# A hybrid attention / delta-rule block on 8 cores: the first modulation weights are loaded and summed by quarters of the model dimension instead of halves, and VectorE alone sums them

## Chip, cores and metric

The kernel runs on the 8 cores of one Trainium2 chip, one program on each. The time is the device time of the slowest core in microseconds. All cores run the same instructions: each computes everything that needs all 512 positions (the two head groups) and keeps only its own 64 positions for the output projection and the channel mixer.

## The reference, cut to what matters here

```python
cond = jax.nn.silu(c)                                   # (1, 2048)
mod = jnp.einsum("bd,de->be", cond, w_ada[l]) + b_ada[l]     # 2048 -> 6 * 2048
sh_m, sc_m, ga_m, sh_f, sc_f, ga_f = jnp.split(mod, 6, axis=-1)
h = modulate(rms_norm(x, norm_mix_pre[l]), sh_m, sc_m)  # h * (1 + scale) + shift
proj = jnp.einsum("btd,de->bte", h, w_in)               # (512, 2048) x (2048, 7192)
...
```

Everything is fp32. `w_ada` is 2048 x 12288: its columns are six groups of 2048, of which the first two (shift and scale of the mixer) are needed before anything can be projected. `x` is 512 x 2048. The product `h @ w_in` contracts over the 2048 model columns, which the kernel holds as 16 blocks of 128 (`k` = 0 to 15).

## The kernel before

**Phase A** is the start of the program: it reads `x`, the shift and scale columns of `w_ada` and the first six loads of `w_in`, and ends when the first six units of the projection (four k units and two v units of the delta-rule heads, and the narrow gate columns called fab) have been accumulated. A "load" is 1 MB of weights in one SBUF slot; slots 0 to 2 are `raw`, 3 to 6 `raw_early`, 7 to 10 the tiles `kv`, which hold `x` first and come free when `x` has been transposed (`xt_done`). SyncE issues the loads in the order of `MIX_LOADS`, each after a wait for the instruction that released its slot, so a load whose slot isn't free holds back all behind it.

**Modulation.** 32 loads `("ada", n)` hold the first 4096 columns of `w_ada`. VectorE multiplies each 128-row block by the condition and adds it to a running tile of 128 partitions (`ada`, one operation for the first block, then `scalar_tensor_tensor`); TensorE then sums over the partitions with a matmul against ones for every 128 columns (`ada_sums`), VectorE adds the bias (`ada_take`) and makes the scale (`mix_scale`). For the last quarter of the rows of each group TensorE does the product itself, with `cond` as the moving column (`ada_cols`: 128 matmuls in all of 128x128 against one column), so VectorE has 24 of the 32 loads. The groups of columns are: scale of columns 0 to 1023 (8 loads), shift of the same (8 loads), then scale and shift of columns 1024 to 1535 (4 and 4), then of 1536 to 2047 (4 and 4).

**Projection.** When shift and scale of some columns are there, ScalarE scales a block of the transposed, normalised `x` (`h_high`, tile xnT), VectorE adds the shift (`shift`), ScalarE rounds it (x_hi) and GpSimd takes the rest (x_lo). Weights are split likewise: `hi` on ScalarE (w_hi), `lo` on VectorE (w_lo). A half load is a "part"; `first_part` multiplies a part, with three matmuls of 512 columns for each pair of operands. Phase A has 12 parts and 336 such matmuls: 3 for each of 7 banks and 16 blocks. The first half of the blocks (parts 0 to 5, 168 matmuls) needs the first 16 ada loads, a quarter more the next 8, the last quarter the last 8.

After part 11 TensorE goes on with the stream of units (`feature_unit`, L544 to L548), and VectorE begins the convolutions (L1696) as soon as the k banks are complete.

Of the kernel before, what the change touches and what calls it, by code (L numbers as in the profile page):

```python
# [21 lines left out]
P = 128  # L22
# [65 lines left out]
ADA_GROUPS = [(4, 2), (0, 2), (6, 1), (2, 1), (7, 1), (3, 1)] + [(sl, 2) for sl in range(8, 24, 2)]  # L88
N_FIRST = 6
ADA_LOADS = [(g, r) for g, (_, ns) in enumerate(ADA_GROUPS) for r in range(4 * ns)]  # L90
ADA_END = [sum(4 * ns for _, ns in ADA_GROUPS[:g + 1]) for g in range(len(ADA_GROUPS))]
N_ADA0 = ADA_END[N_FIRST - 1]

# [12 lines left out]
N_KV_SLOTS_FROM, N_PHASE_A = 16, len(MIX_LOADS)  # L106
# [14 lines left out]
MIX_SLOT = []  # L121
for _at in range(len(MIX_LOADS)):
    if _at < N_KV_SLOTS_FROM:
        MIX_SLOT.append(_at % (N_RAW + N_EARLY))
    elif _at <= MIX_AT["w", 5]:
        MIX_SLOT.append((2, 7, 8, 9, 10, 0, 1)[(_at - N_KV_SLOTS_FROM) % 7])
    elif _at < N_PHASE_A:
        MIX_SLOT.append((1, 2, 7, 8, 9, 10)[(_at - MIX_AT["w", 5] - 1) % 6])
    else:
        _free = (0, 1, 2, 10) if _at < N_KV_SLOT_END else (0, 1, 2)  # L130
        MIX_SLOT.append(min(_free, key=lambda s: max(a for a in range(_at) if MIX_SLOT[a] == s)))

A_PARTS = [(0, 0), (0, 1), (1, 0), (1, 1), (2, 0), (2, 1), (3, 0), (3, 1), (5, 0), (4, 0), (4, 1), (5, 1)]
A_BLOCKS = [(0, 1), (2, 3), (4, 5), (6, 7), (0, 1, 2, 3), (4, 5, 6, 7),
            (8, 9), (10, 11), (8, 9, 10, 11), (12, 13), (14, 15), (12, 13, 14, 15)]


def part_of(part):

    return A_PARTS[part] if part < 2 * N_A else (part // 2, part % 2)  # L140

# [13 lines left out]
def on_pe(n):  # L155

    g, r = ADA_LOADS[n]
    return g < N_FIRST and r >= 3 * ADA_GROUPS[g][1]


def ada_ops(n):

    return sum(4 // ADA_GROUPS[ADA_LOADS[m][0]][1] for m in range(n) if not on_pe(m))


def ada_full(n):

    return sum(end <= n for end in ADA_END)


# [29 lines left out]
def build(nc, I, consts, tmask, out):  # L200
# [5 lines left out]
    with ctx:  # L206
# [312 lines left out]
        def _(pe):  # L519
# [77 lines left out]
            def ada_cols(g):  # L597

                ns = ADA_GROUPS[g][1]
                if g:  # L600
                    pe.wait_ge(S["ada_taken"], g)
# [1604 lines left out]
```

## Time and profile before

| | |
|---|---|
| median of 3 runs | 1408.88 us (1408.79 to 1413.66) |
| profiled execution, its own time | 1422.6 us |
| its span on the slowest core (core 6) | 1420.8 us |
| spans of the 8 cores | 1394.8 to 1420.8 us |
| busy: TensorE, VectorE, ScalarE, GpSimd | 85%, 71%, 48%, 16% of the span |
| read from HBM by a core | 325.3 MB, mean 229 GB/s |

The span is the time between the first and the last instruction of a core; 1.8 us of the profiled time lie around it. Busy shares are means over stages of different kinds, so the stage that the change touches has to be read by itself, in the timeline.

### The profile page before, as it was taken

What the parts mean: (1) busy time and instruction counts of PE and PEld (TensorE: products, weight loads), DVE (VectorE), ACT (ScalarE), POOL (GpSimd) and SP (SyncE); (2) the same over time, 40 slices, a digit from 0 to 9 for tenths busy, and PEclk for the clock granted to TensorE, in tenths of its full rate; (3) what the DMA queues carried; (4) which work ended last, traced back from release to release, by engine and by line L of the source; (5) the groups of instructions that cost most, each with busy time, mean ns of one, the idle gap of its engine ahead of it and who ended that gap; (6) DMA issues with size and microseconds to landing.
All of it is one profiled execution on the core that took longest, in us unless ns stands there. A gap on an engine that the chain in (4) does not pass through costs nothing. (4 is left out here: it accounts for less than half of the span.)

```text
span 1420.8 us, 15104 instructions; the slowest of 8 cores (1394.8 to 1420.8 us)
## 1 busy us (share of the span) xinstructions
PE 1201.4 (85%) x5694; PEld 904.6 (64%) x5694; DVE 1015.1 (71%) x1337; ACT 686.0 (48%) x867; POOL 232.0 (16%) x154
## 2 busy tenths in 40 slices
PE   0679989889888886988998887986999989898986
PEld 0667777767767674877786675754555655555553
DVE  0529457866786666577657667586789898989797
ACT  4323215636343544522233123475677776677766
POOL 2003100021312120233221000000022111222110
PEclk9658879999999998999999888997888888889898
DMA  9982835555464636455747897589999999999980
GB/s 242 309 277 81 271 114 178 149 161 180 132 186 143 207 120 184 126 178 185 216 142 217 270 289 237 196 261 316 328 332 333 336 328 336 331 337 329 334 298 15
DMA packets 144648, 326.85 MB, mean 230 GB/s; under 512 B 5586, under 2 KB 61058, under 8 KB 138366
## 3 DMA queue, kind: packets, MB, share of 16 engines
q1 hardware_dynamic: 141952, 316.06, 68.7%
q0 software_dynamic: 2016, 5.60, 2.3%
q10 hardware_dynamic: 608, 4.23, 0.9%
q8 instruction: 45, 0.74, 0.2%
q14 instruction: 27, 0.22, 0.0%
HBM read 325.31 MB, written 0.56 MB: 229 GB/s over the span
## 5 line engine op out<-in xcount | busy, mean ns | idle before, releaser
L1517 DVE TENSOR_TENSOR w_lo<-raw,w_hi 128x1024 fp32r<-128x1024 f32 x188 | 236.1, 1269 | 79.1 <-ACT w_hi L1052 78.6
L1517 DVE TENSOR_TENSOR w_lo<-raw_ffn,w_hi 128x1024 fp32r<-128x1024 f32 x170 | 230.3, 1373 | 37.6 <-ACT w_hi L1052 37.0
L1052 ACT ACTIVATE w_hi<-raw 128x1024 fp32r<-128x1024 f32 x196 | 201.8, 1054 | 111.5 <-DMA raw<-w_in 60.0
L1052 ACT ACTIVATE w_hi<-raw_ffn 128x1024 fp32r<-128x1024 f32 x192 | 201.1, 1058 | 87.8 <-PE acc L1010 37.3
L544 PE MATMUL acc<-x_hi,w_hi 128*128 128x512 f32 x416 | 175.9, 423 | 9.8 <-DVE w_lo L1517 9.3
L546 PE MATMUL acc<-x_lo,w_hi 128*128 128x512 f32 x416 | 175.2, 421 | 0.0
L548 PE MATMUL acc<-x_hi,w_lo 128*128 128x512 f32 x416 | 172.7, 415 | 0.0
L1558 DVE SCALAR_TENSOR_TENSOR ada_one<-raw,cond,ada_one 128x1024 f32<-128x1024 f32 (+1 forms) x105 | 142.1, 1354 | 27.6 <-DMA raw<-w_ada 24.5
L1477 POOL TENSOR_TENSOR work<-work,cst 128x512 f32<-128x512 f32 x48 | 73.1, 1531 | 188.6 <-PE G L574 127.4
L544 PEld LDWEIGHTS acc<-x_hi,w_hi 128*128 128x128 f32 x416 | 82.9, 199 | 27.9 <-issue 11.9
L1026 PE MATMUL G<-w_hi,hid 128*128 128x512 f32 x176 | 80.4, 457 | 21.0 <-DVE w_lo L1517 16.4
L548 PEld LDWEIGHTS acc<-x_hi,w_lo 128*128 128x128 f32 x416 | 82.8, 199 | 15.5
L1505 POOL TENSOR_TENSOR w_lo<-raw_ffn,w_hi 128x1024 fp32r<-128x1024 f32 x22 | 55.9, 2539 | 224.6 <-ACT w_hi L1052 224.6
L546 PEld LDWEIGHTS acc<-x_lo,w_hi 128*128 128x128 f32 x416 | 83.2, 200 | 14.6 <-issue 0.5
L1008 PE MATMUL acc<-w_hi,h_hi 128*66 128x512 f32 x176 | 76.8, 436 | 9.4 <-DVE w_lo L1517 8.3
L574 PE MATMUL G<-work 128*128 128x128 f32 x432 | 59.5, 282 | 25.3 <-issue 13.1
L1010 PE MATMUL acc<-w_hi,h_lo 128*66 128x512 f32 x176 | 75.9, 431 | 0.0
L1009 PE MATMUL acc<-w_lo,h_hi 128*66 128x512 f32 x176 | 75.8, 431 | 0.0
L1854 DVE TENSOR_TENSOR work<-work,G 128x256 f32<-128x256 f32 x40 | 16.8, 421 | 82.3 <-PE G L806 82.2
L1027 PE MATMUL G<-w_lo,hid 128*128 128x512 f32 x176 | 75.2, 427 | 0.0
L574 PEld LDWEIGHTS G<-work 128*128 128x128 f32 x432 | 54.2, 196 | 31.6 <-issue 30.6
L1207 ACT ACTIVATE work<-G 128x512 f32<-128x512 f32 x40 | 23.8, 595 | 96.2 <-PE G L525 96.2
(366 smaller groups left out, 2314.4 us busy)
## 6 DMA issues: line engine op xcount, KB each, us to landing
raw<-w_ada SPq DMA_DIRECT2D x78, 1024.0 KB, 6.2
raw_ffn<-w_up SPq DMA_DIRECT2D x63, 1024.0 KB, 11.1
raw<-w_in SPq DMA_DIRECT2D x46, 1024.0 KB, 6.3
raw_ffn<-w_down SPq DMA_DIRECT2D x33, 1024.0 KB, 10.4
raw<-w_up SPq DMA_DIRECT2D x25, 1024.0 KB, 10.8
raw<-w_out SPq DMA_DIRECT2D x16, 1024.0 KB, 6.6
raw<-w_down SPq DMA_DIRECT2D x11, 1024.0 KB, 10.8
kv<-w_in SPq DMA_DIRECT2D x10, 1024.0 KB, 8.1
```

The source lines that it names most:

```text
L544: mm(acc[u % 2][:, :], hi[:, c], xs(x_hi, k), start=k == 0, stop=False)
L546: mm(acc[u % 2][:, :], hi[:, c], xs(x_lo, k), start=False, stop=False)
L548: last = mm(acc[u % 2][:, :], lo[:, c], xs(x_hi, k), start=False, stop=k == KB - 1)
L574: last = mm(out_[:, h * P:(h + 1) * P], lhs(h), rhs(h), start=True, stop=True)
L1008: mm(dst, xt(h2_hi, k), hi, start=k == 0, stop=False)
L1009: mm(dst, xt(h2_hi, k), lo, start=False, stop=False)
L1010: last = mm(dst, xt(h2_lo, k), hi, start=False, stop=k == KB - 1)
L1026: mm(G[q][:, :], lhs, part_at(w_hi, part)[:, c], start=p == 0 and kk == 0, stop=False)
L1027: last = mm(G[q][:, :], lhs, part_at(w_lo, part)[:, c], start=False, stop=p == NB - 1 and kk == 4 * n - 1)
L1052: A(part_at(w_hi, part), src_of(part), ACT.Copy).then_inc(S["hi_ready"], 1)
L1517: TT(part_at(w_lo, part), src_of(part), part_at(w_hi, part).bitcast(F32), ALU.subtract)\
L1558: ins = STT(total, src, cond[:, k:k + 1], total, ALU.mult, ALU.add)
```

## The change

Phase A goes by quarters. Each of the 32 loads now holds, of 256 rows of `w_ada`, the 512 scale columns and the 512 shift columns of the same quarter of the model dimension, so 8 loads (not 16) complete what four blocks of `x` need. Since those two sets of columns lie apart in `w_ada`, one such load is issued as two DMAs of 512 KB with rows of 2 KB. `ada_cols` is gone: VectorE has all 32 loads. The parts of `w_in` and the blocks of `first_part` are in the order of the quarters, three parts to a quarter, and slots are given out by the position in `A_ORDER` (VectorE's order of work) at which they come free.

```diff
-ADA_GROUPS = [(4, 2), (0, 2), (6, 1), (2, 1), (7, 1), (3, 1)] + [(sl, 2) for sl in range(8, 24, 2)]
-N_FIRST = 6
+ADA_GROUPS = [(q, 4 + q) for q in range(4)] + [(sl, sl + 1) for sl in range(8, 24, 2)]
+N_FIRST = 4
+N_ADA0 = 8 * N_FIRST
...
-MIX_LOADS = [("ada", n) for n in range(16)] + [("w", n) for n in (0, 1, 2)]
-MIX_LOADS += [("ada", n) for n in range(16, 24)] + [("w", 3), ("w", 5)]
-MIX_LOADS += [("ada", n) for n in range(24, N_ADA0)] + [("w", 4)]
+A_ORDER = [("ada", n) for n in range(8)]
+for _q in range(4):
+    A_ORDER += [("mods", _q), ("shift", 4 * _q), ("lo", 3 * _q), ("shift", 4 * _q + 1)]
+    _next = [("ada", n) for n in range(8 * _q + 8, 8 * _q + 16)] if _q < 3 else []
+    A_ORDER += _next[:1] + [("shift", 4 * _q + 2), ("lo", 3 * _q + 1), ("shift", 4 * _q + 3)]
+    A_ORDER += _next[1:2] + [("lo", 3 * _q + 2)] + _next[2:]
+
+MIX_LOADS = []
+for _q in range(4):
+    MIX_LOADS += [("ada", n) for n in range(8 * _q, 8 * _q + 8)]
+    MIX_LOADS += [[("w", 0), ("w", 1)], [("w", 2)], [("w", 3), ("w", 4)], [("w", 5)]][_q]
...
+A_PARTS = [(0, 0), (0, 1), (1, 0), (2, 0), (2, 1), (1, 1), (3, 0), (3, 1), (4, 0), (5, 0), (5, 1), (4, 1)]
+A_BLOCKS = [b for q in range(4) for b in ((4 * q, 4 * q + 1), (4 * q + 2, 4 * q + 3), tuple(range(4 * q, 4 * q + 4)))]
...
+                    a, b = ADA_GROUPS[n // 8]
+                    rows = w_ada[n % 8 * 256:(n % 8 + 1) * 256, :]
+                    dst = mix_place(at).rearrange("p (k s c) -> p k s c", k=2, s=2)
+                    src = rows.rearrange("(k p) (s c) -> p k s c", p=P, c=512)[:, :, a:b + 1:b - a, :]
+                    if b - a > 1:
+                        for k in range(2):
+                            sp.dma_start(dst[:, k], src[:, k]).then_inc(mix_landed(at)[0], 16)
+                        return
...
-            def ada_cols(g):
...
             for part in range(2 * N_A):
                 first_part(part)
-                if part in (2, 4, 6, 8):
-                    n = 16 + 4 * (part // 2)
-                    ada_cols(part // 2 + 1)
-                    ada_sums(n)
+                if part in (2, 5, 8):
+                    ada_sums(8 * (part // 3 + 2))
...
-            h_high(1, range(0, 8), {3: 2, 7: 3})
-            for p in range(4, 8):
-                hi(p)
-            h_high(2, range(8, 12), {11: 8})
-            hi(9)
-            h_high(3, range(12, 16), {13: 10})
+            for q in range(4):
+                hi(3 * q)
+                hi(3 * q + 1)
+                h_high(q + 1, range(4 * q, 4 * q + 4), {4 * q + 3: 3 * q + 2})
```

On TensorE, between the transposes of `x` (L525, in the changed kernel L535) and the first projection matmul (fab), the order before ends with these rows; nb is the bank of the sums, `gate` the running tile of the second group:

```order
L592 MATMUL nb<-cst,ada_one 128x1 x8
L525 MATMUL G<-cst,kv 128x128 x16
L610 MATMUL nb<-cond,raw 128x1 x32
L592 MATMUL nb<-cst,gate 128x1 x8
L669 MATMUL G<-x_hi,fab_hi 128x512
```

and the changed kernel has there:

```order
L622 MATMUL G<-cst,work 128x128
L633 MATMUL G<-cst,work 128x128 x5
L535 MATMUL G<-cst,kv 128x128 x64
L602 MATMUL nb<-cst,ada_one 128x1 x8
L655 MATMUL G<-x_hi,fab_hi 128x512
```

Both groups of 32 column products and one of the two groups of sums are gone from ahead of the first projection matmul, and all 64 transposes of `x` stand together.

On VectorE, from the bias of the modulation that opens the projection (mod) on, before:

```order
L1584 TENSOR_TENSOR s_mix<-s_mix,vec 128x8
L1577 SCALAR_TENSOR_TENSOR xnT<-work,mod,xnT 128x512 x2
L1517 TENSOR_TENSOR w_lo<-raw,w_hi 128x1024
L1577 SCALAR_TENSOR_TENSOR xnT<-work,mod,xnT 128x512 x2
L1556 TENSOR_SCALAR ada_one<-kv,cond 128x512
L1558 SCALAR_TENSOR_TENSOR ada_one<-kv,cond,ada_one 128x512 x3
```

and in the changed kernel, from the same place up to the bias of the second quarter:

```order
L1562 TENSOR_TENSOR s_mix<-s_mix,vec 128x4
L1555 SCALAR_TENSOR_TENSOR xnT<-work,mod,xnT 128x512
L1496 TENSOR_TENSOR w_lo<-raw,w_hi 128x1024
L1555 SCALAR_TENSOR_TENSOR xnT<-work,mod,xnT 128x512
L1534 TENSOR_SCALAR gate<-raw,cond 128x1024
L1536 SCALAR_TENSOR_TENSOR gate<-raw,cond,gate 128x1024
...
L1536 SCALAR_TENSOR_TENSOR gate<-kv,cond,gate 128x1024 x6
L1536 SCALAR_TENSOR_TENSOR gate<-raw,cond,gate 128x1024 x4
L1536 SCALAR_TENSOR_TENSOR gate<-kv,cond,gate 128x1024 x2
L1511 TENSOR_TENSOR mod<-nb,vec 128x2x4
```

A quarter is now 16 operations of 128x1024 on the loads of the next quarter, four shifts, three w_lo and three small operations. In SyncE's queue the loads behind the first seven are, in the changed kernel (kv0 and kv1 are slots 7, 8 and 9, 10; two DMAs of 128x2x512 are one ada load):

```order
L490 DMA raw<-w_ada 128x2x512 x2
L498 DMA raw<-w_in 128x4x512
L498 DMA raw<-w_in 128x8x256
L490 DMA raw<-w_ada 128x2x512 x2
L490 DMA kv0<-w_ada 128x2x512 x4
L490 DMA kv1<-w_ada 128x2x512 x4
L490 DMA raw<-w_ada 128x2x512 x4
```

The first two loads of `w_in` have moved from behind 16 ada loads to behind 8.

## Rows read from the trace of the kernel before

**Rows 1.** Spans of the slowest, next and a fast core; granted TensorE clock.

```profile
core 4: 1395.1 us, clock 0.887
core 5: 1419.8 us, clock 0.883
core 6: 1420.8 us, clock 0.879
```

**Rows 2.** Core 6, stretches: us, busy (instructions) of PE, PEld, DVE, ACT, POOL, then clock, DMA share, GB/s.

```profile
80.00:100.00 20.00, 13.70 (x65) 13.73 (x65) 4.38 (x4) 2.35 (x3) 0.00 (x0) 0.50 0.99 306
110.00:140.00 30.00, 30.00 (x137) 25.12 (x136) 27.12 (x30) 8.73 (x13) 10.52 (x7) 0.85 0.21 71
160.00:170.00 10.00, 10.00 (x34) 8.61 (x34) 6.34 (x10) 4.41 (x7) 3.11 (x2) 0.54 1.02 325
190.00:215.00 25.00, 20.21 (x100) 17.27 (x99) 8.87 (x14) 7.82 (x11) 4.78 (x4) 0.80 0.00 1
```

**Rows 3.** What SyncE's queue waited for, 0 to 240 us: total, times, longest.

```profile
SPq L488 <- DVE w_lo L1517: 88.1, 6, 33.1
```

**Rows 4.** TensorE in order of time, core 6: start, duration; then the idle time before and its end.

```profile
58.41 0.98 PE L610 MATMUL nb<-cond,raw_early 128*128 128x1 f32 x4 [0.23 <-DMA raw<-w_ada]
86.30 13.79 PE L610 MATMUL nb<-cond,raw 128*128 128x1 f32 x64 [7.08 <-DMA raw<-w_ada]
99.94 3.55 PE L592 MATMUL nb<-cst,gate 128*128 128x1 f32 x16
108.94 0.77 PE L669 MATMUL G<-x_hi,fab_hi 128*128 128x512 f32 x1 [5.44 <-issue]
136.70 1.03 PE L592 MATMUL nb<-cst,ada_one 128*128 128x1 f32 x8
209.14 0.77 PE L669 MATMUL G<-x_hi,fab_hi 128*128 128x512 f32 x1 [4.79 <-POOL x_lo L1454]
232.10 0.43 PE L544 MATMUL acc<-x_hi,w_hi 128*128 128x512 f32 x1
```

**Rows 5.** VectorE in order of time, core 6, same columns.

```profile
50.95 2.60 DVE L1558 SCALAR_TENSOR_TENSOR ada_one<-raw_early,cond,ada_one 128x1024 f32<-128x1024 f32 x2 [0.87 <-DMA raw_early<-w_ada]
103.53 0.17 DVE L1531 TENSOR_TENSOR mod<-nb,vec 128x8 f32<-128x8 f32 x1 [19.01 <-PE nb L592]
104.14 0.17 DVE L1584 TENSOR_TENSOR s_mix<-s_mix,vec 128x8 f32<-128x8 f32 x1
105.17 1.42 DVE L1577 SCALAR_TENSOR_TENSOR xnT<-work,mod,xnT 128x512 f32<-128x512 f32 x2 [0.86 <-ACT xnT L1089]
118.15 4.93 DVE L1558 SCALAR_TENSOR_TENSOR ada_one<-kv,cond,ada_one 128x512 f32<-128x512 f32 x4
123.00 1.22 DVE L1517 TENSOR_TENSOR w_lo<-kv,w_hi 128x1024 fp32r<-128x1024 f32 x1
138.05 3.11 DVE L1558 SCALAR_TENSOR_TENSOR gate<-kv,cond,gate 128x512 f32<-128x512 f32 x4
204.99 0.16 DVE L1584 TENSOR_TENSOR s_mix<-s_mix,vec 128x4 f32<-128x4 f32 x1
226.00 0.75 DVE L1696 TENSOR_SCALAR kv<-acc,vec 128x512 f32<-128x512 f32 x1
```

**Rows 6.** GpSimd in order of time, core 6: the remainder of x.

```profile
118.31 3.44 POOL L1454 TENSOR_TENSOR x_lo<-xnT,x_hi 128x512 fp32r<-128x512 f32 x2 [4.67 <-ACT x_hi L1098]
207.73 2.51 POOL L1454 TENSOR_TENSOR x_lo<-xnT,x_hi 128x512 fp32r<-128x512 f32 x2 [31.14 <-ACT x_hi L1098]
```

**Rows 7.** Core 5, in order of time: TensorE and VectorE.

```profile
55.45 0.50 PE L610 MATMUL nb<-cond,raw_early 128*128 128x1 f32 x4
203.62 0.76 PE L669 MATMUL G<-x_hi,fab_hi 128*128 128x512 f32 x1 [4.79 <-POOL x_lo L1454]
225.28 0.39 PE L544 MATMUL acc<-x_hi,w_hi 128*128 128x512 f32 x1
```

**Rows 8.** The page's DMA issues: KB each, median us from issue to landing.

```profile
raw<-w_ada SPq DMA_DIRECT2D x78, 1024.0 KB, 6.2
```

More of the change, by code:

```diff
@@ L152, in conv_at @@
     return h if kind == "k" else 4 + h
[L155 to L163, printed above, removed]
 def ada_full(n):
-    return sum(end <= n for end in ADA_END)
+    return n // 8
 class Chain:
@@ L356, in mix_landed @@
         def mix_landed(at):
-            return raw_in[MIX_SLOT[at]], 16 * MIX_SLOT[:at + 1].count(MIX_SLOT[at])
+            dmas = [2 if m < ("ada", N_ADA0) and m[0] == "ada" else 1 for m in MIX_LOADS]
+            return raw_in[MIX_SLOT[at]], 16 * sum(dmas[a] for a in range(at + 1) if MIX_SLOT[a] == MIX_SLOT[at])
         def ffn_place(wn):
@@ L589, in ada_sums @@
                         pe.wait_ge(S["ada_taken"], ada_n)
[L590 to L591 removed]
+                    pe.wait_ge(S["ada_step"], 16 * (ada_n + 1))
+                    for c in range(8):
                         last = mm(nb[:, c:c + 1], ada_acc[ada_n][:, c * P:(c + 1) * P], ones[:, 0:1],
@@ L1540, in ada @@
                     at = MIX_AT["ada", n]
-                    g, r = ADA_LOADS[n]
-                    ns = ADA_GROUPS[g][1]
-                    total = ada_acc[g][:, 0:512 * ns]
-                    for kk in range(4 // ns):
-                        k = r * (4 // ns) + kk
+                    g = n // 8
+                    total = ada_acc[g]
+                    for kk in range(2):
+                        k = n % 8 * 2 + kk
                         if kk == 0:
@@ L1637, in _ @@
-            ada_take(6)
-            mix_scale(12, 16)
-            shift(12, 13)
-            lo(10)
-            shift(14, 15)
-            lo(11)
+            for kind, n in A_ORDER:
+                if kind == "ada":
+                    run(ada(n, n + 1), 2)
+                    if n == 4:
+                        v.wait_ge(S["vec_t"], 2)
+                        copy(vec[:, P:5 * P], G[1][:, :]).then_inc(S["vec_ready"], 1)
+                        copy(vec[:, 5 * P:6 * P], G[4][:, 0:P]).then_inc(S["vec_ready"], 1)
+                        v.wait_ge(S["vec_ready"], 3)
+                elif kind == "mods":
+                    if n == 0:
+                        v.wait_ge(S["fab_split_hi"], 1)
+                        TT(fab_lo[:, :], fab_raw[:, :], fab_hi[:, :].bitcast(F32), ALU.subtract)\
+                            .then_inc(S["fab_split_lo"], 1)
+                        v.wait_ge(S["own_in"], 16)
+                    ada_take(n + 1)
+                    mix_scale(4 * n, 4 * n + 4)
+                elif kind == "shift":
+                    shift(n)
+                else:
+                    lo(n)
```

154 lines of the change are left out of this document (36 added, 118 removed).

## The prediction, made before the changed kernel had run

> **What bounds the kernel now.** The change touches phase A alone, so the spans of the cores come first and then only the first 240 us. The cores differ: 5 and 6 end last, core 4 some 25 us earlier [rows 1]. I read core 6 and repeat the sum on core 5.
>
> In the timeline of TensorE the first projection matmul starts at 108.9 us and the stream behind phase A at 232.1 us [rows 4]. So 336 matmuls stand in 123 us, and nothing of the projection in the first 109 us. What holds back the start is a chain: the 16th ada load lands at about 86 us, then come 64 records of column products (13.8 us) and the sums (3.6 us) on TensorE at the half clock, then bias and scale on VectorE, then shift, x_hi and x_lo [rows 2, 4, 5]. The stretches show the other side: between 80 and 100 us the DMA engines are full (share 0.99, 306 GB/s), yet from 110 to 140 us their share is 0.21 and from 190 to 215 us it is nothing [rows 2]. The waits of SyncE's queue say why: it waits 88 us in total for w_lo, up to 33 us at a time, since loads of w_in sit in slots until TensorE's pace lets VectorE split them [rows 3]. So first the transfers are the bound while TensorE idles, and then TensorE is while the queue idles. The two lie one after the other; that is where something is to be had.
>
> **The change step by step, on core 6.** The first seven loads go into the same slots in the same order, with the same bytes around them, so their landings stay; what differs is that they are two DMAs of rows of 2 KB. Rows of 2 KB ran at 325 GB/s at a share of 1.02 between 160 and 170 us, against 306 between 80 and 100 us, when loads with rows of 4 KB were among them [rows 2], so I cost that at nothing; the bound from the other side is the second rival's.
>
> *First modulation.* The 8th load landed at 58.4 us, when TensorE's wait for it ended [rows 4]. VectorE does two operations on each load, 2.60 us [rows 5], and is through with load 6 by then (load 5 was done at 53.5 us, which leaves 4.9 us for the 2.6 of load 6): 61.0 us. The sums are 8 matmuls for 1024 columns, as before for a group of two slices, and these (16 records, two for each fp32 matmul) took 3.55 us at the half clock [rows 4]; with 0.1 us of signalling: 64.7. Bias and scale end 0.8 us after the bias starts (103.53 to 104.31; one of four operations is gone, so 0.6) [rows 5]: scale ready at **65.3 us**. From there to the first projection matmul it took 108.94 - 104.31 = 4.6 us the first time and 209.14 - 205.15 = 4.0 us the last [rows 4, 5]; I take 4.4: TensorE starts at 69.7 us instead of 108.9. The loads of w_in for it are next in the queue and land 3.4 us (1.049 MB at 306 GB/s) and 6.9 us after the 8th ada load; the first has to be rounded to w_hi before ScalarE turns to xnT at 65.3, and 58.4 + 3.4 + 2.2 for its two halves is 64.0. So that is just covered. If that cover went, the start would be late by what the load is late.
>
> *TensorE in a quarter.* 84 matmuls took 232.10 - 209.14 = 23.0 us in the last quarter, which began at the half clock after idling [rows 4]. That leaves it idle before each next quarter, as the next sum shows, so only the last one is on the path, and each starts at the half clock as that one did: its 23.0 us hold that price.
>
> *VectorE in a quarter.* Between two moments of "scale ready": 0.9 us for ScalarE's first scaling; four shifts at 0.66 (1.42 for two, less overlap) are 2.7; three w_lo at 1.14 to 1.22 are 3.5; 16 operations at 1.30, the first of them some 0.5 shorter, are 20.3 [rows 5]. With GpSimd at work VectorE is slower: four operations of 512 columns took 4.93 us beside two x_lo and 3.11 us without, 1.8 us more, so 0.9 per x_lo [rows 5, 6]; four of them are 3.6. Sum 31.0. Then VectorE waits for the sums, and bias and scale follow, 0.1 + 3.55 + 0.6: **35.3 us a quarter**. VectorE thus takes over 16 operations (8 loads of 2), 21 us in all that TensorE's column products had spared it, and they are all on this path; the 128 products that leave TensorE (13.8 us for 64 records at the half clock [rows 4]) were on the path too, ahead of the start.
>
> *The transfers in a quarter.* From the 8th ada load to the 32nd there are 24 ada loads and five of w_in: 29 x 3.43 = 99.5 us, so it lands at 157.9 and VectorE could be done with it at 160.5. By VectorE's own pace the last scale is ready at 65.3 + 3 x 35.3 = 171.2, and its last ada operation ends 4.3 us before, at 166.9. So the transfers have 6 us to spare and VectorE sets the pace; they would take over at 3.65 us a load, 287 GB/s. Slots don't hold the queue back by this order: an ada slot returns when VectorE has used it, and some five loads are in flight or landed ahead. The one close place is load 9 of the ada, which waits for the slot of load 8: issued at 61 us, while the two w_in loads are still arriving until 65.3. For single loads that come late for all that I add 1 us.
>
> *End of phase A.* 171.2 + 4.4 + 23.0 = 198.6, with the 1 us 199.6 instead of 232.1: 32.5 us less. The first load behind phase A no longer waits for a slot until 216 us, but VectorE's first convolution started at 226.0, about when the k banks were complete (24 matmuls before 232.1) [rows 5], so that gives nothing more. On core 5 the 8th load was there about 3.0 us earlier (55.45 against 58.41) and the last quarter took 225.28 - 203.62 = 21.7 us [rows 7]: 62.3 + 105.9 + 4.4 + 21.7 + 1 = 195.3, against 225.3: 30.0 less.
>
> *Behind phase A* nothing is changed but slot numbers, nothing waits for a fixed time, and the channel mixer's loads begin when the mixer ends; so the whole rest moves forward. Core 5 would end at 1419.8 - 30.0 = 1389.8 and core 6 at 1420.8 - 32.5 = 1388.3 [rows 1]: the slowest at 1389.8, with 1.8 us around it 1391.6, which is 31.0 less than the profiled 1422.6. The profiled execution is 13.7 us over the median of 1408.9, and its slow cores are those whose first loads landed late, so in an ordinary run the gain is perhaps a little less (a core like 4, which is early, has less to win). I take 30 us: **1379 us**.
>
> The Trainium skill, page "SBUF — State Buffer", section on who interferes with whom, says that VectorE and GpSimd share a pair of ports under an exclusive lock, held for a whole instruction, when VectorE's operation has two SBUF inputs. By that rule a contended x_lo of 1.7 us would stop VectorE for 1.7 us, not 0.9. The rows here show 0.9, and the sum goes by them; by the rule it would be 3.3 us more a quarter, the first rival's size.
>
> **The rivals.** *1. Quarters are longer: VectorE or the transfers at 37 to 39 us.* If each x_lo cost VectorE its whole 1.72 us [rows 6], a quarter were 35.3 + 4 x 0.82 = 38.6, and three of them 10 us later. Transfers would have to fall to 265 GB/s to do the same (29 x 3.96 = 114.8, then 2.6 and 4.3 us: 180 instead of 171). Either leaves 20 us: about 1389. For it: the engines that share this stretch now all work at once. Against: the durations are from this very stretch.
>
> *2. Slower than before: the fixed part of a DMA isn't overlapped.* Each ada load is two DMAs now. From issue to landing a load alone takes 6.2 us [rows 8], against 3.43 of transfer at 306 GB/s, so up to 2.8 us are fixed. If these were paid once more for each of the 24 ada loads between the 8th and the 32nd, the 32nd would land at 225 and the last scale be ready at 232, against 205 before: about 27 us slower, 1436. It decides where the last scale comes at 205, the load at 198: 40 / 24 = 1.7 us a load. Against: with several in flight the engines were at a share of 0.99 [rows 2], so fixed parts overlap; I see no reason that halves would not. The Trainium skill's page "DMA: Bandwidth & Descriptors", section Bandwidth, has the rule that DMAs should be batched to at least 1 MiB, with some 2.0 us fixed for each; an estimate by that page, with nothing overlapped, would be 24 x 2.0 = 48 us more, the last scale at 213 and some 8 us slower than before; no run here has halves to hold against it yet.
>
> *3. The gain is given back behind phase A.* The stretch behind it is dense on VectorE; if a load order or slot there were to wait where it didn't, most of the 30 us might be lost: about 1400. Against: order and waits are the same as before but for slot numbers, and the queue comes in earlier.
>
> *4. More.* If TensorE's sums ran at the full clock (8 records in 1.03 us, so 2.1 for 16 [rows 4]) and the last quarter too, it would be 4 x 1.5 + some 3 us less, and the gain 39: 1370.
>
> **How the numbers follow.** Forecast (gain 24 to 36 us) 0.62; rival 1 0.16; rival 2 0.03; rival 3 0.07; rival 4 0.10; no difference of note 0.02. The range takes in rivals 1 and 4 and goes some 5 us beyond each: 1366 to 1395. Half a percent, 7 us, is what a measurement of this kernel can tell from no change. Faster by more than that: 0.94; within: 0.03; slower: 0.03.
>
> **What would show it.** Right: a first projection matmul near 70 us and a last quarter starting at 174 to 178; scale ready four times, 35 to 36 us apart; VectorE idle between 66 and 167 for little but the sums; a DMA share over 0.8 until 160; TensorE idle some 8 to 12 us before each quarter; the distance from the first L544-kind matmul to the end of each core as before, 1188.7 us on core 6. Wrong: quarters of 37 us or more with VectorE waiting for w_ada (transfers) or with longer operations (ports); a first scale ready later than 68; or a rest that has grown.

## The result, and the profile after

The changed kernel took **1390.6 us** (median of 4 runs, 1383.6 to 1392.9), the kernel before 1409.0 beside it: a ratio of 0.985 (95% interval 0.981 to 0.990), 18.4 us less. Forecast were 1379 and 30 us. The profiled execution took 1392.8 us against 1422.6 before, 29.8 less, where 31.0 stood in the forecast. That the two differences are 11 us apart is the main thing to explain. In some executions, of the kernel before and of others alike, the cores of one die ran at a clearly lower granted clock and the time was some per cent longer; they are left out of every median, ratio and mean here.

The spans first, for the cores of [rows 1] and the one that now ends last:

```profile
core 4: 1383.4 us, clock 0.912
core 5: 1372.0 us, clock 0.918
core 6: 1380.4 us, clock 0.917
core 7: 1390.9 us, clock 0.910
```

Core 4 gained 11.7 us, core 5 47.8. Every granted clock is higher than before. Next TensorE on core 6 in order of time, the counterpart of [rows 4]: sums, then the first projection matmul of each quarter, and the first of the stream behind phase A.

```profile
65.41 3.57 PE L602 MATMUL nb<-cst,ada_one 128*128 128x1 f32 x16 [6.06 <-DVE ada_one L1536]
73.60 0.76 PE L655 MATMUL G<-x_hi,fab_hi 128*128 128x512 f32 x1 [4.62 <-issue]
104.92 3.55 PE L602 MATMUL nb<-cst,gate 128*128 128x1 f32 x16 [9.49 <-DVE gate L1536]
113.05 0.76 PE L655 MATMUL G<-x_hi,fab_hi 128*128 128x512 f32 x1 [4.59 <-POOL x_lo L1433]
140.84 3.55 PE L602 MATMUL nb<-cst,ada_one 128*128 128x1 f32 x16 [6.89 <-DVE ada_one L1536]
148.97 0.76 PE L655 MATMUL G<-x_hi,fab_hi 128*128 128x512 f32 x1 [4.59 <-POOL x_lo L1433]
...
176.77 3.55 PE L602 MATMUL nb<-cst,gate 128*128 128x1 f32 x16 [6.15 <-DVE gate L1536]
184.91 0.77 PE L655 MATMUL G<-x_hi,fab_hi 128*128 128x512 f32 x1 [4.59 <-POOL x_lo L1433]
...
205.54 0.39 PE L554 MATMUL acc<-x_hi,w_hi 128*128 128x512 f32 x1
```

TensorE starts at 73.6 us instead of 108.9 and leaves phase A at 205.5 instead of 232.1. The quarters' starts are 39.5, 35.9 and 35.9 us apart, and TensorE always waits for VectorE ahead of the sums. VectorE on core 6 over the start and the first quarter, for [rows 5], with GpSimd below it for [rows 6]:

```profile
62.75 2.61 DVE L1536 SCALAR_TENSOR_TENSOR ada_one<-raw,cond,ada_one 128x1024 f32<-128x1024 f32 x2 [0.81 <-DMA raw<-w_ada]
69.09 0.17 DVE L1511 TENSOR_TENSOR mod<-nb,vec 128x8 f32<-128x8 f32 x1 [3.16 <-PE nb L602]
69.50 0.16 DVE L1562 TENSOR_TENSOR s_mix<-s_mix,vec 128x4 f32<-128x4 f32 x1
...
79.40 1.78 DVE L1555 SCALAR_TENSOR_TENSOR xnT<-work,mod,xnT 128x512 f32<-128x512 f32 x1
81.11 3.51 DVE L1536 SCALAR_TENSOR_TENSOR gate<-kv,cond,gate 128x1024 f32<-128x1024 f32 x2
84.54 1.21 DVE L1496 TENSOR_TENSOR w_lo<-raw,w_hi 128x1024 fp32r<-128x1024 f32 x1
85.68 8.05 DVE L1536 SCALAR_TENSOR_TENSOR gate<-kv,cond,gate 128x1024 f32<-128x1024 f32 x6
96.60 2.60 DVE L1536 SCALAR_TENSOR_TENSOR gate<-raw,cond,gate 128x1024 f32<-128x1024 f32 x2 [2.88 <-DMA raw<-w_ada]
99.45 2.61 DVE L1536 SCALAR_TENSOR_TENSOR gate<-raw,cond,gate 128x1024 f32<-128x1024 f32 x2 [0.25 <-DMA raw<-w_ada]
102.17 2.60 DVE L1536 SCALAR_TENSOR_TENSOR gate<-kv,cond,gate 128x1024 f32<-128x1024 f32 x2
108.91 0.16 DVE L1562 TENSOR_TENSOR s_mix<-s_mix,vec 128x4 f32<-128x4 f32 x1
```

```profile
79.08 1.55 POOL L1433 TENSOR_TENSOR x_lo<-xnT,x_hi 128x512 fp32r<-128x512 f32 x1 [2.49 <-ACT x_hi L1079]
81.93 1.60 POOL L1433 TENSOR_TENSOR x_lo<-xnT,x_hi 128x512 fp32r<-128x512 f32 x1 [1.29 <-ACT x_hi L1079]
```

Load 8 is through at 65.4 us, not 61.0; VectorE waits 2.9 us for one load at 96.6; and operations beside x_lo are longer (the shift 1.78 us, 0.74 alone). The stretches of [rows 2] and the waits of [rows 3], core 6:

```profile
80.00:100.00 20.00, 15.42 (x68) 12.34 (x66) 16.45 (x13) 1.58 (x2) 2.24 (x2) 0.98 0.99 314
110.00:140.00 30.00, 20.89 (x84) 16.77 (x84) 29.19 (x23) 7.03 (x10) 5.70 (x4) 0.84 0.89 274
160.00:170.00 10.00, 10.00 (x45) 8.24 (x44) 9.54 (x9) 0.98 (x2) 0.00 (x0) 1.00 0.83 256
190.00:215.00 25.00, 25.00 (x113) 20.38 (x113) 17.26 (x21) 10.43 (x15) 1.20 (x1) 1.00 0.25 85
```

```profile
SPq L498 <- DVE w_lo L1496: 57.4, 5, 15.6
```

The queue no longer stands for 33 us; from 110 to 140 us the DMA share is 0.89 where it was 0.21, and VectorE is busy 29.2 of 30 us.

**Means over the eight cores**, worked out from the same rows of each core, in us ("scale ready" is the end of the s_mix row, "phase A ends" the first matmul of the stream behind):

| | first matmul | scale ready | phase A ends (single cores) |
|---|---|---|---|
| before | 103.9 | 99.2, 156.0, 197.3 | 223.0 (214.2 to 232.1) |
| forecast by the steps | 67.3 | 62.9, 98.2, 133.5, 168.8 | 195.9 |
| changed | 71.3 | 67.4, 105.5, 141.4, 177.3 | 202.4 (196.3 to 207.3) |
| changed, second profile | 70.1 | 66.1, 103.6, 139.5, 175.4 | 200.8 (192.5 to 207.0) |

The row "before" rests on one profiled execution. The forecast's row puts its steps on each core's own landing of the 8th load before (53.6 to 58.4, mean 56.0) and own last quarter (mean 21.7).

**Behind phase A** the profiled execution before was an unusual one. In the channel mixer, core 6, the first line is of the kernel before, the second of the changed one (stretch, busy time of TensorE, granted clock, DMA share, GB/s):

```profile
1000.00:1100.00 100.00, 96.50 (x383) 0.82 1.00 331
```

```profile
1000.00:1100.00 100.00, 93.67 (x404) 0.98 1.00 332
```

From 1000 to 1300 us the clock is 0.84 to 0.93 on the cores of the kernel before, and 0.97 or 0.98 on all eight of both profiles of the changed kernel. Its channel mixer took 406.8 us on the mean of the cores from its first matmul of the up projection to the last of the down projection; it took 398 to 400 in every other profile, that of the first experiment included, which is the kernel before but for its sums. In 36 other executions of the kernel before, taken beside the experiments, the mean over the cores' spans is 1396.6 us (1392.5 to 1402.2) and the slowest core 1408.4; the profiled one had 1406.6 and 1420.8. The changed kernel in nine: 1377.1 (1373.5 to 1380.6). The mean over the cores scatters less than the slowest, and by it the change gives **19.5 us**.

### The profile page after: what moved, and what is told of

It reads as the page before. It is cut to its first block and busy times, and to the rows that moved or that the text cites. A ratio compares the mean times of both kernels' runs of the same rounds, so it can differ in the third digit from the quotient of the medians.

```text
span 1390.9 us, 14607 instructions; the slowest of 8 cores (1369.2 to 1390.9 us)
## 1 busy us (share of the span) xinstructions
PE 1140.1 (82%) x5438; PEld 846.8 (61%) x5438; DVE 1038.9 (75%) x1323; ACT 684.9 (49%) x867; POOL 229.8 (17%) x154
## 5 line engine op out<-in xcount | busy, mean ns | idle before, releaser
L1496 DVE TENSOR_TENSOR w_lo<-raw,w_hi 128x1024 fp32r<-128x1024 f32 x194 | 242.5, 1267 | 67.2 <-ACT w_hi L1036 66.7
L1036 ACT ACTIVATE w_hi<-raw 128x1024 fp32r<-128x1024 f32 x202 | 208.2, 1054 | 113.8 <-DMA raw<-w_in 63.6
L1496 DVE TENSOR_TENSOR w_lo<-raw_ffn,w_hi 128x1024 fp32r<-128x1024 f32 x170 | 237.7, 1419 | 23.6 <-ACT w_hi L1036 22.4
L1036 ACT ACTIVATE w_hi<-raw_ffn 128x1024 fp32r<-128x1024 f32 x192 | 200.6, 1057 | 78.6 <-PE acc L994 29.1
L554 PE MATMUL acc<-x_hi,w_hi 128*128 128x512 f32 x416 | 178.9, 430 | 11.3 <-DVE w_lo L1496 9.9
L556 PE MATMUL acc<-x_lo,w_hi 128*128 128x512 f32 x416 | 179.0, 430 | 0.0
L558 PE MATMUL acc<-x_hi,w_lo 128*128 128x512 f32 x416 | 175.8, 423 | 0.0
L1536 DVE SCALAR_TENSOR_TENSOR ada_one<-raw,cond,ada_one 128x1024 f32<-128x1024 f32 x97 | 132.5, 1366 | 27.4 <-DMA raw<-w_ada 24.8
L554 PEld LDWEIGHTS acc<-x_hi,w_hi 128*128 128x128 f32 x416 | 84.4, 203 | 30.3 <-issue 12.6
L992 PE MATMUL acc<-w_hi,h_hi 128*66 128x512 f32 x176 | 71.2, 405 | 12.3 <-DVE w_lo L1496 9.4
L1010 PEld LDWEIGHTS G<-w_hi,hid 128*128 128x128 f32 x176 | 37.3, 212 | 54.2 <-DVE w_lo L1496 42.0
L993 PE MATMUL acc<-w_lo,h_hi 128*66 128x512 f32 x176 | 70.1, 398 | 0.0
## 6 DMA issues: line engine op xcount, KB each, us to landing
raw<-w_ada SPq DMA_DIRECT2D x24, 512.0 KB, 11.6
```

The source lines that it names most:

```text
L554: mm(acc[u % 2][:, :], hi[:, c], xs(x_hi, k), start=k == 0, stop=False)
L556: mm(acc[u % 2][:, :], hi[:, c], xs(x_lo, k), start=False, stop=False)
L558: last = mm(acc[u % 2][:, :], lo[:, c], xs(x_hi, k), start=False, stop=k == KB - 1)
L992: mm(dst, xt(h2_hi, k), hi, start=k == 0, stop=False)
L993: mm(dst, xt(h2_hi, k), lo, start=False, stop=False)
L1010: mm(G[q][:, :], lhs, part_at(w_hi, part)[:, c], start=p == 0 and kk == 0, stop=False)
```

## The experiments

They ask what each part of the change is worth and where phase A lost 6.5 us against the forecast. "Mean of cores" is the span averaged over the cores and a kernel's executions.

**1. No column products, but still halves.** The kernel before; VectorE sums all loads of phase A:

```diff
-    return g < N_FIRST and r >= 3 * ADA_GROUPS[g][1]
+    return False
...
-            ada_cols(0)
...
-            ada_cols(1)
```

> One part of the change alone: the kernel before, in halves and with its own order of loads, but VectorE sums all 32 loads of the first modulation and TensorE makes no column products. In the kernel before the first scale is ready at 99.2 us and phase A ends at 223.0 us on the mean of the 8 cores; in the changed one phase A ends at 202.4. Theory A (the gain comes from the quarters, because the projection starts after 8 loads and its matmuls lie beside the transfers): this kernel starts its projection 8 to 10 us earlier, since 13.8 us of products leave the chain ahead of it and 2.6 us of VectorE take their place, but the later part is paced by VectorE, which has 10 us more; phase A ends 5 to 12 us earlier than before, at 211 to 218, and the time is 1397 to 1405. Rival B (the column products on TensorE, and the slots that waited for them, were the cost, the order of work little): phase A ends at 205 or earlier and the time is within 5 us of the changed kernel's 1390.6.

Measured: 1393.8 us, ratio 0.988 (0.982 to 0.995); mean of cores 1382.5. First matmul at 90.9, phase A ends at 208.8. So the removal of the products alone gives 14.2 of the 20.6 us in phase A, and 14.1 of 19.5 in the span. Phase A thus ends between the two theories (211 to 218, and 205 or earlier), and the time is the rival's, within 5 us of the changed kernel: the products were most of the cost, the order of the work less. In the kernel before they held slots too, since a load that TensorE multiplies gives its slot back only after them. On core 6 SyncE's queue waited for TensorE (L610 are the products) for 27.4 us, two times, in the first 240 us:

```profile
SPq L488 <- PE nb L610: 27.4, 2, 18.3
```

That wait, which the prediction does not name, is gone here; but the 16th load is there at 79.4 us instead of 81.2 on the mean of the cores, so most of the 13 us at the start is the products' own time. The queue still stands for w_lo, by its row on core 6:

```profile
SPq L488 <- DVE w_lo L1513: 98.0, 8, 30.6
```

**2. Rows of 4 KB, one DMA a load.** Other columns are loaded, so the sums are those of other modulations.

```diff
-                    a, b = ADA_GROUPS[n // 8]
+                    a, b = ADA_GROUPS[n // 8] if n >= N_ADA0 else (2 * (n // 8), 2 * (n // 8) + 1)
...
-            dmas = [2 if m < ("ada", N_ADA0) and m[0] == "ada" else 1 for m in MIX_LOADS]
+            dmas = [1 for m in MIX_LOADS]
```

> The changed kernel, but each of the 32 first loads of w_ada takes 1024 neighbouring columns, as one DMA with rows of 4 KB, instead of two slices of 512 as two DMAs with rows of 2 KB. The sums are then of other columns than the modulation wants: only the time is to be read. In the changed kernel VectorE was through with the 8th load at 63.1 us on the mean of the cores, where 61 was forecast for the slowest one. Theory A (halved DMAs and shorter rows cost nothing once several are in flight; the late 8th load is the spread of the start, which is there in the kernel before too): the 8th load is summed within 1 us of 63 and the last scale ready within 1.5 us of 176.1 on the mean. Rival (the split costs, in the first 8 loads above all, where the transfers are the bound): the 8th load is through at 59 to 61, phase A ends 3 us or more earlier, and the intervals between scales behind it stay at 35.9.

Measured: 1387.8 us, 0.983 (0.977 to 0.989), mean of cores 1374.5; VectorE is through with load 8 at 57.0 instead of 63.0 (means), phase A ends at 195.2. Of the 7.2 us in phase A only 2.6 show in the mean of cores. The row of load 8 on core 6, to be held against the one at 62.75 above:

```profile
55.60 2.60 DVE L1536 SCALAR_TENSOR_TENSOR ada_one<-raw,cond,ada_one 128x1024 f32<-128x1024 f32 x2 [0.34 <-DMA raw<-w_ada]
```

The forecast's "I cost that at nothing" was wrong by 6 us, give or take 1: the second profile of the changed kernel has 62.0 for 63.0. That is rows and DMAs together; experiments 5 and 6 part them.

**3. Another slot for the load behind load 8.** The ninth load goes into a slot that nothing has used yet, instead of waiting for that of load 8.

```diff
-        MIX_SLOT.append(min(_free, key=lambda s: freed(_last[s]) if _last[s] >= 0 else 7.5))
+        MIX_SLOT.append(min(_free, key=lambda s: freed(_last[s]) if _last[s] >= 0 else 6.5))
```

> The changed kernel with one number of the slot plan changed, so that load 8 of w_ada goes into a slot that x leaves, free at some 57 us, and not into that of load 7, free only when VectorE has summed it at 63 us. In the changed kernel the DMA share falls to 0.4 to 0.65 between 60 and 70 us, and the first interval between two scales is 35.9 to 40.9 us (mean 38.1) where the other two are 35.9 on every core. Theory A (that interval is longer because the queue stood behind this one wait): the gap in the transfers goes, the first interval is 35.9 to 36.5 on all cores, phase A ends some 2 us earlier on the mean (200.4) and 4 to 5 on the cores that had 40. Rival (the bandwidth is short there in any case, since all cores load at once): the first interval keeps a mean of 37.5 or more.

Measured: first interval between scales 36.2 instead of 38.1, the others 35.9; phase A ends at 200.2. The wait of VectorE at 96.6 us came from this slot. The time, 1394.2 us, 0.988 (0.981 to 0.995), with a mean of cores of 1378.9, shows nothing of the 2 us: four executions scatter by as much.

**4. GpSimd doesn't read.** x_lo is set to zero; the projection thus lacks the x_lo part.

```diff
-                TT(xs(x_lo, k), xs(xnT, k), xs(x_hi, k).bitcast(F32), ALU.subtract).then_inc(S["h_ready"], 1)
+                nc.gpsimd.memset(xs(x_lo, k).bitcast(F32), 0.0).then_inc(S["h_ready"], 1)
```

> The changed kernel, but GpSimd writes zeros to x_lo and reads nothing, so the low part of x is left out of the products: only the time is to be read. An interval of 35.9 us between two scales holds four x_lo. Theory A (GpSimd's reads slow VectorE by 0.9 us for each x_lo): the last two intervals are 32.3 us. Rival 1 (an exclusive lock for the whole operation, 1.3 to 1.6 us each): 30.2 us or less. Rival 2 (no sharing of note; the two engines' records only overlap in time): 35.5 to 35.9. If the first interval then exceeds the others by more than before, it is the transfers that bound it.

Measured: 1387.3 us in one execution; the interval falls from 35.9 to 30.3 us where loads are there in time, and grows to 37.4 where they aren't. By the yardstick set before the run 30.3 is rival 1's number (30.2 or less, the exclusive lock), but the operations don't bear it out. On core 6 the shift beside x_lo, and then the pair at 81.11, are now

```profile
76.61 0.74 DVE L1555 SCALAR_TENSOR_TENSOR xnT<-work,mod,xnT 128x512 f32<-128x512 f32 x1
77.56 2.60 DVE L1536 SCALAR_TENSOR_TENSOR gate<-kv,cond,gate 128x1024 f32<-128x1024 f32 x2 [0.20 <-DMA kv<-w_ada]
```

1.78 - 0.74 = 1.04 and 3.51 - 2.60 = 0.91; the four of a quarter sum to 4.1 us, 1.03 each against the 0.9 of the forecast. x_lo itself takes 1.26 to 1.8 us. The rest is TensorE's: where VectorE is through earlier, TensorE has idled less before the sums, and they run at the full clock or near it. The sums of the last quarter on core 0, in the changed kernel and here:

```profile
174.97 3.54 PE L602 MATMUL nb<-cst,gate 128*128 128x1 f32 x16 [5.94 <-DVE gate L1536]
```

```profile
166.49 1.97 PE L602 MATMUL nb<-cst,gate 128*128 128x1 f32 x16 [2.38 <-DVE gate L1536]
```

VectorE's wait for them falls from 3.73 to 2.15 us, and 4.1 + 1.6 = 5.7 is the whole of the 5.6 us by which that interval is shorter (30.3 for 35.9). The same run shows what comes next: with VectorE faster, the loads are the bound.

**5 and 6. Two DMAs of 4-KB rows; one DMA of 2-KB rows.** Both load other columns than the sums need.

```diff
+                        for k in range(2):
+                            sp.dma_start(dst[:, k], src[:, k]).then_inc(mix_landed(at)[0], 16)
...
+                        src = w_ada[n % 4 * 512:(n % 4 + 1) * 512, col:col + 512]
```

> The kernel with rows of 4 KB again (neighbouring columns, so the sums are of other columns and only the time is to be read), but each load issued as two DMAs of 512 KB, as in the changed kernel. With one DMA of 4 KB rows the 8th load was summed at 57.0 us on the mean of the cores, with two DMAs of 2 KB rows at 63.0. Theory C (the number of DMAs costs the 6 us): 62 to 64 us here. Rival (the length of the rows does): 56 to 58 us.

> The other half of that question: each load is one DMA of 512 rows by 512 columns, rows of 2 KB (other data than the sums want; only the time is to be read). Theory C (the number of DMAs): 8th load summed at 56 to 58 us on the mean. Rival (short rows lose to the 8 KB rows of x, which arrive at the same time on ScalarE's queue): 62 to 64 us.

Measured: load 8 is through at 58.7 and 63.3 us, so of the 6 us the length of the rows makes 4.3 (63.0 - 58.7) to 6.3 (63.3 - 57.0) and the second DMA at most 1.7 (58.7 - 57.0). Times of one execution each: 1382.3 and 1392.4 us. By both expectations it is the rows, with little left for the second DMA.

How they do it can be read from the packets, most of which are one row each. ScalarE's queue (q10), which brings x, and SyncE's (q1) on core 6 up to 20 us, in experiment 2 and in the changed kernel (packets, MB, share of the engines' time):

```profile
q10 hardware_dynamic: 441, 3.26, 51.4%
q1 hardware_dynamic: 450, 1.61, 28.5%
```

```profile
q10 hardware_dynamic: 476, 3.52, 51.8%
q1 hardware_dynamic: 479, 1.34, 25.0%
```

Both queues get nearly the same number of packets, so the one with the shorter rows gets fewer bytes. The Trainium skill, page "DMA: Bandwidth & Descriptors", section "Queues, rings and completion order", states that a DMA engine goes round its queues packet by packet; the trace agrees. But that is 0.27 MB, 0.9 us at 306 GB/s, and x is in at 27.7 us against 28.5 (means), so it is the small part. The larger one stands in SyncE's own queue, up to the landing of load 8, at 55.6 and at 62.75 us:

```profile
q1 hardware_dynamic: 2960, 10.17, 56.3%
```

```profile
q1 hardware_dynamic: 5994, 11.19, 58.9%
```

The queue's transfers up to load 8 are 9.3 MB. With rows of 2 KB it had moved 1.0 MB more of the loads behind when load 8 was complete, 3.3 us at 306 GB/s; on the mean of the cores it is 11.1 to 11.2 MB in five runs with rows of 2 KB and 10.2 to 10.5 in four with 4 KB. The rest is a lower rate, 295 to 302 GB/s between 30 and 52 us against 310 to 313. Why the last packets of a load come so late among shorter rows, no run here shows.

**7. Quarters with column products.** Loads 7 and 8 of each eight go to TensorE, as a quarter of the loads did before.

```diff
+def on_pe(n):
+    return n < N_ADA0 and n % 8 >= 6
...
+                    if ada_n < N_FIRST:
+                        ada_cols(ada_n)
```

> The other part of the change alone: the changed kernel's quarters, but TensorE makes the column products of the last two of each eight loads (32 matmuls a quarter), as in the kernel before; VectorE has 12 operations a quarter instead of 16. Theory A (products are dear only where TensorE has to make them ahead of the start at the half clock; in its idle time before a later quarter they are nearly free and spare VectorE 5.2 us): first scale ready some 4 us later than 67.4 on the mean, intervals of 31 to 34 us, set by the transfers, phase A ends at 196 to 201 instead of 202.4. Theory B (products on TensorE are what cost in the kernel before, wherever they stand: 7 us of them a quarter on the chain between the last load and the scale): intervals of 36 to 38, phase A ends at 206 or later and half or more of the gain of 20.6 us is gone.

Measured: 1423.3 us, **slower** than before, 1.009 (1.006 to 1.013), as theory B has it and worse: the first scale is ready at 77.6 us, 10 later than in the changed kernel, the first interval is 50.0 us, the two others 39.9, and phase A ends at 232.7. On core 6 the products begin with

```profile
64.79 0.98 PE L616 MATMUL nb<-cond,raw_early 128*128 128x1 f32 x4 [7.27 <-DMA raw<-w_ada]
...
78.44 3.55 PE L632 MATMUL nb<-cst,ada_one 128*128 128x1 f32 x16
```

78.44 - 64.79 = 13.7 us in the first quarter, at the half clock, and 13.8 again in the second, after 6.3 us of idling. In the third and fourth they follow the projection at once and take 9.6 to 11.1 us on the eight cores: they begin at the full clock (0.58 us for four records) and end at the half (0.99). The long first interval has another cause: load 9 waits for the slot of a load that TensorE multiplies, and the queue stands until 78.6 us, with a DMA share of 0.01 from 70 to 80 us. Its row for phase A on core 6:

```profile
SPq L503 <- PE nb L616: 42.6, 3, 24.1
```

So of the 30.3 us to the changed kernel 22 arise up to the second scale, from products at the half clock and from the slots that they hold. The last 8 are TensorE as the bound: 10.3 us of products, 3.55 of sums, 4.8 of waiting for x_lo and 21.3 of projection in series make the 39.9. What quarters with two products would give with other slots and landed loads, no run here shows.

**8. One load of eight on TensorE,** and the slot of experiment 3: `n % 8 >= 7` in the lines above.

> A candidate for a better version: the changed kernel with the column products of one load of each eight (the last) on TensorE, 16 matmuls a quarter, and the slot plan of the third experiment. Theory A: first scale ready within 1.5 us of 67, intervals 33.3 to 34.5, phase A ends at 195 to 198 on the mean of the cores, the time 1383 to 1387. Theory B (products cost wherever they are): intervals 36 or more, phase A ends at 201 to 205.

Measured: 1393.4 us, 0.986 (0.981 to 0.992), mean of cores 1378.9, above the 1383 to 1387 of theory A; intervals 33.3 to 33.6 as it asked, but the first scale at 72.0, since the first product stands ahead of everything, on five of the eight cores at the half clock throughout (6.95 us). Phase A ends at 197.9.

**9. TensorE kept busy.** Five matmuls without use ahead of the sums, with experiment 3's slot:

```diff
+                    fill = 0 < ada_n < N_FIRST
+                    if fill:
+                        for _ in range(5):
+                            mm(nb[:, 8:504], ones, cst[:, 8:504], start=True, stop=True)
                     pe.wait_ge(S["ada_step"], 16 * (ada_n + 1))
```

> The changed kernel with the load order of the third experiment and, behind each of the first three quarters of the projection, five matmuls of 128x496 whose result nobody uses, so that TensorE idles less before the sums of the second to fourth quarter. Their records should take some 0.43 us each at the full clock (a like matmul takes 1.0 us for its two), so about 4.5 us of the 6 to 8 us of idling. Theory A (the sums and the first matmuls of a quarter run at the half clock because TensorE stood still for 6 to 8 us ahead of them, and shortening that to 1 to 4 us keeps the full clock): the sums fall from 3.55 to about 2.1 us, the three intervals between scales from 36.2, 35.9, 35.9 to about 34.5 each, the last quarter of matmuls is 1 to 2 us shorter, and phase A ends at 193 to 196 instead of 200.2 on the mean of the cores; time about 1387. Theory B (the remaining waits, for VectorE and then 4.6 us for x_hi and x_lo, are enough to lose the clock anyway): sums at 3.5, intervals 35.9, phase A ends at 200 and the time is that of the third experiment, about 1393. If the five matmuls end after VectorE's last operation of the quarter, they delay the sums and the intervals grow instead.

Measured: 1385.7 us, 0.982 (0.978 to 0.986), mean of cores 1373.9. Intervals 35.5, 35.0, 34.6 (36.2, 35.9, 35.9 without), phase A ends at 198.0. On core 7:

```profile
91.17 4.32 PE L603 MATMUL nb<-cst 128*128 128x496 f32 x10
97.42 2.77 PE L606 MATMUL nb<-cst,gate 128*128 128x1 f32 x16 [1.93 <-DVE gate L1540]
...
125.83 4.32 PE L603 MATMUL nb<-cst 128*128 128x496 f32 x10
132.48 3.57 PE L606 MATMUL nb<-cst,ada_one 128*128 128x1 f32 x16 [2.33 <-DVE ada_one L1540]
```

Theory A in part: the sums fall to 1.95 to 2.9 us in 17 of the 24 later quarters (three on each core) and stay at 3.5 to 3.6 in the others, after much the same idle time (1.2 to 2.8 us, and 2.3 to 4.6); and after the 4.6 us behind them the projection begins at the half clock again (20.8 to 22.3 us a quarter, as without). Of the 5.0 us to experiment 3 in the mean of cores only 2.2 lie in phase A.

**10 and 11. The product from the second quarter on,** of the last load of the eight, or of the sixth:

```diff
-    return n < N_ADA0 and n % 8 >= 7
+    return 8 <= n < N_ADA0 and n % 8 >= 7
...
+    return 8 <= n < N_ADA0 and n % 8 == 5
```

> The changed kernel with the load order of the third experiment, and in the second to fourth quarter the eighth load of each is multiplied on TensorE (32 records of column products) instead of VectorE; in the first quarter VectorE takes all eight loads, so that nothing stands at the half clock ahead of the first projection matmul. Theory A (the effects of the third and eighth experiments add: TensorE has 6 to 8 us of idling in a quarter that these products use, and VectorE is the pace): first scale at 66.8, intervals 33.4, last scale at 167, phase A ends at 191 to 194 on the mean of the cores, 3 to 5 us before the eighth experiment's 197.9; time 1385 to 1389. Theory B (what TensorE then does ahead of the sums at the half clock, 32 records in up to 7 us, eats the 2.5 us that VectorE saves): intervals of 35 to 36, phase A ends at 198 to 200, time 1391 to 1394.

> As the tenth experiment, but TensorE's product in the second to fourth quarter is that of the sixth load of the eight instead of the last. That load has landed before TensorE comes to it, so its 32 records follow the last matmul of the quarter before at once. Theory A (in the tenth experiment the product cost 7 us at the half clock because TensorE first stood still until the last load had landed; started at once it runs at the full clock, some 3.8 us, and the sums behind it need not wait for it): the product ends before VectorE's last operation, sums of 2.1 to 3.6 us, intervals of 32 to 33.5 us where VectorE is the pace, and 34 to 35 in the last one, where the loads can't come faster (the fourth experiment took 103.6 us for the three); first scale at 67, last at 168 to 170, phase A ends at 192 to 195 on the mean of the cores, time 1382 to 1387. Theory B (TensorE's work after the last matmul of a quarter costs as much there as it saves on VectorE, wherever it stands): intervals of 35 to 36, phase A ends at 200, time 1391 to 1394.

Measured for 10: 1387.0 us, 0.984 (0.980 to 0.988), mean of cores 1373.6; the first interval is 38.9, the others 33.2 and 35.0, and phase A ends at 201.1. So theory B was nearer in the profiled execution, the slowest but one of the six, and the time is theory A's. On core 1, where the last load came late:

```profile
101.58 6.96 PE L614 MATMUL nb<-cond,kv 128*128 128x1 f32 x32 [5.23 <-DMA kv<-w_ada]
```

For 11: **1386.4 us, 0.983 (0.979 to 0.987), mean of cores 1370.1**; intervals 35.2, 33.3, 33.3, phase A ends at 193.8. On core 6 the same product of a load long landed:

```profile
93.12 3.75 PE L614 MATMUL nb<-cond,kv 128*128 128x1 f32 x32
99.86 3.57 PE L630 MATMUL nb<-cst,gate 128*128 128x1 f32 x16 [2.99 <-DVE gate L1570]
```

Started straight behind the projection it is 3.75 us (3.6 to 4.3 in all quarters and cores), not 6.96, and done before VectorE is. The first interval is 1.7 us above the upper end of what was expected. By the mean of cores 11 is 7.0 us better than the changed kernel, about four times the standard error of the difference (1.4 and 0.9 us for the two means), and 3.5 better than 10, about twice.

**12. The changed kernel again.**

> The changed kernel once more, unchanged, in five rounds beside the eleventh, to have its time and its marks from a second profiled execution. If the 18.4 us of its result are what it gives: ratio 0.984 to 0.989, first scale at 67 to 68, intervals of 35.9 or a little more in the first, phase A ends at 200 to 203 on the mean of the cores, and the single cores lie up to 6 us from where they lay in the first profile.

Measured: 1388.6 us, 0.984 (0.980 to 0.989), mean of cores 1376.9, with the marks in the table above; the first scale is at 66.1, below the 67 to 68 expected. Core 5 ended phase A at 192.5 after 197.7, core 7 at 195.5 after 202.4: single cores do move by 5 to 7 us from one execution to the next.

## Why the prediction came out 12 us low

Right were the mechanism and its order: the start of the projection by VectorE's finishing of eight loads, VectorE as the pace of the quarters, TensorE waiting ahead of each sum, and a rest that follows. Wrong were two terms of the sum ahead of the second scale and the last step. The gap of 11.6 us parts into 6.5 us in phase A, 2.9 in the step from the profiled execution to the median, and 2.2 between phase A's gain and that of the medians (20.6 and 18.4), which is within the scatter. Point by point, as means over the cores:

- *The last step:* "I take 30 us". It turned a gain read on the two slowest cores of one execution into that of the median and took off 1 us. By its own rules the forecast was 27.1 us for phase A on the mean of the cores (223.0 - 195.9); cores 5 and 6 were the late ones, which had most to win (core 4's phase A went from 214.2 to 204.7, 9.5 us, core 6's from 232.1 to 205.5). The 13.7 us of the profiled execution over the median were put down to late first loads; the runs show that most of it was the clock in the channel mixer, 406.8 us against 399. The 29.8 us between the profiles are 20.6 of phase A, 6.9 of the rest, and 2.4 since the slowest core stood 14.2 over the mean before and 11.8 after; only the first is the change's. That they came so near the 31.0 of the forecast is luck.
- *First modulation, the largest miss:* 62.9 forecast, 67.4 measured, 4.5 late. "I cost that at nothing" was the mis-sized term: rows of 2 KB cost 4.3 to 6.3 us there (experiments 2, 5, 6). It was read from GB/s between 160 and 170 us; what counted was when one load is complete, and the rate doesn't tell that. On core 6 the scale came at 69.7, past the 68 that the prediction named as a sign of being wrong.
- *The one close place,* the slot of load 8, priced with 1 us for all single loads: the first interval is 38.1 instead of 35.3. Some 1.9 us of it are this slot (experiment 3).
- *The quarter:* 35.3 forecast, 35.9 measured for the second and third interval, on every core. x_lo costs 1.03 each, not 0.9, which makes 0.5 of the 0.6 us. By the exclusive lock of the Trainium skill's page "SBUF — State Buffer", section "Who interferes with whom", x_lo would have cost its whole 1.26 to 1.8 us, and a quarter taken 36.7 to 38.9. Experiment 4 has operation for operation 0.91 to 1.12, so less than the whole instruction was lost, though by as little as 0.2 us for the shortest x_lo (1.05 of 1.26).
- *End of phase A:* 26.1 us from the last scale and 1 for late loads forecast, 25.1 measured. The first matmul came 4.0 us after the scale, not 4.4; the last quarter took 21.1 us, not 21.7 (20.6 on core 6, not 23.0), as TensorE came to the full clock sooner, which is a part of rival 4; and the 1 us for late loads fell due in the first interval instead.
- 4.5 + 2.8 + 1.2 - 2.0 = 6.5, which is 202.4 - 195.9.
- *The rivals:* 1 was half right, in size rather than in cause: it asked for 10 us more, 6.5 came, and mostly ahead of the quarters. 2, split DMAs unhidden, decided only from 1.7 us a load; experiments 2 and 5 leave at most 1.7 for eight loads together. The Trainium skill, page "DMA: Bandwidth & Descriptors", section "Bandwidth", has the rule of at least 1 MiB a DMA. The 2.0 us fixed stand in its section "Anatomy of one DMA — SWDGE (gpsimd) path", measured for DMAs that GpSimd issues. SyncE's halves cost far less here, with several in flight. 3 did not come: from the end of phase A to that of the core it is 1176.7 us, in the execution before 1183.6.

What stays open: why the channel mixer of one execution got a lower clock, why experiment 9's sums keep the full clock in some quarters only, and why a load of 2-KB rows is complete so late.

## What to carry to other kernels

Before a sum made on a profile is carried to the median, hold its mean over the cores and its granted clock, stretch by stretch, against the other runs: a core that is late in one execution is another one in the next, and what it would gain isn't what the kernel gains. Here removing the products gave 14 us and quarters 5 more on top, while quarters with two loads of eight on TensorE lost 12 us to the kernel before (mean of cores 1408.6 against 1396.6): ask of a finer stage whether the engine that it feeds is free ahead of each, and how long each of its operations holds a slot that the next transfer waits for. A little work for an engine that idles belongs straight behind its last dense stretch, on data that has landed, not behind the wait. And when the first of several transfers decides, look at when it is complete, not at the rate of all.

## What the runs showed of the hardware

- The same 32 records of column products took 3.6 to 4.3 us straight behind the projection (experiment 11) and 6.96 after 2.7 to 5.3 us of idling (experiment 10), the full clock and the half. 64 of them straight behind it took 9.6 to 11.1 us and ended at the half clock (experiment 7).
- While x arrived, the queues of ScalarE and SyncE got the same number of packets to 2% (441 and 450, 476 and 479), whatever the length of their rows.
- Eight loads of 1 MB in rows of 2 KB were through 4.3 to 6.3 us later than in rows of 4 KB; when the eighth was complete its queue had moved 11.2 MB, not 10.2. Behind the start, the DMA engines moved 314 GB/s with them at a share of 0.99, against 306 before.
- A VectorE operation of two SBUF inputs lost 0.91 to 1.12 us to a GpSimd subtraction of 1.26 to 1.8 us.
- The second and third interval between scales were 35.9 us on each of the eight cores, while phase A's end scatters by 11 to 15 us: the scatter is made ahead of the second scale.
